# A hybrid attention, convolution and mixture-of-experts step: the output bias b2 added ahead of the expert loop, tail tables loaded later, residual products split, first two experts peeled

### What does this kernel compute?

```python
def moe(x, router_w, router_b, w1, b1, w2, b2):
    logits = x @ router_w + router_b
    top_vals, top_idx = lax.top_k(logits, 4)
    gates = softmax(top_vals)
    ...                       # rows sorted by expert, in blocks
    h = x_pad[tok] @ w1[e] + b1[e]
    y = clamped_swiglu(h) @ w2[e] + b2[e]
    ...                       # each row times its gate, added to its token
xp = xp + mo[:256]; xs = xs + mo[256:]
y = rms_norm(x, final_norm_g)
```

### What does the change do?

- b2 is added once for all tokens, ahead of the loop: VectorE forms a table Gg (token by expert, the gate or zero), TensorE turns it into four copies in four groups of 32 partitions, ScalarE copies it to SBUF (GT), and six products of 32 rows add GT times b2 to the PSUM banks of the tokens. b2 is loaded four times instead of twice. The two b2 products of each block go; the first w2 product of a block starts the sum.
- The tables for the tail (final_norm_g twice, and selection tables; 1 MB) are asked for after the first `turn_x`, not after the rows are stored; VectorE waits for them inside the loop.
- The identity products of the residual are split: those of tile 0 go ahead of the rank products, those of tile 1 stay behind them.
- Block counts are written after the tables; on TensorE the first two experts are written out ahead of the loop, so that their counts are read before the wait for the first gathered rows.

```diff
@@ sync
-            for n in range(2):
-                sp.dma_start(b2q[E * n:E * n + E, :], b2[0, :, 512 * n:512 * n + 512]).then_inc(b2_in, 16)
+            for q in range(4):
+                n = q % 2
+                sp.dma_start(b2q[E * q:E * q + E, :], b2[0, :, 512 * n:512 * n + 512]).then_inc(b2_in, 16)
             for i in range(NT):
                 sp.wait_ge(h_out[i], 16)
+            sp.wait_ge(xtp_ready, 1)
             sp.dma_start(gfin, final_norm_g.partition_broadcast(P)).then_inc(tail_in, 16)
@@ scalar
+            act.wait_ge(S["gt_tp"], 1)
+            act.copy(GT, PS[:, MIX, 0:TPAD]).then_inc(S["gt_ok"], 1)
             act.wait_ge(S["tab_ok"], 5)
@@ tensor
             mm(PS[:, 0, 0:E * (NT + 1)], ones, cum[:, :, :].rearrange("p i e -> p (i e)"), start=True, stop=False, skip_group_check=True)
+            def residual(i):
+                for n in range(2):
+                    last = mm(PS[:, OB[i][n], :], ident, X[:, i, 512 * n:512 * n + 512], start=True, stop=True)
+                return last
+            residual(0)
             pe.wait_ge(S["m_ok"], 2)
...
-            for i in range(2):
-                for n in range(2):
-                    last = mm(PS[:, OB[i][n], :], ident, X[:, i, 512 * n:512 * n + 512], start=True, stop=True)
-            last.then_inc(S["res_done"], 1)
-            keep_clock(2, MIX)
+            residual(1).then_inc(S["res_done"], 1)
+            keep_clock(3, MIX)
...
             last.then_inc(S["tab_done"], 1)
-            pe.wait_ge(b2_in, 32)
+            pe.wait_ge(S["g_ok"], 1)
+            for i in range(NT):
+                for q in range(4):
+                    last = mm(PS[E * q:E * q + E, MIX, P * i:P * i + P], Gg[:, i, :], ident, start=True, stop=True)
+            last.then_inc(S["gt_tp"], 1)
+            pe.wait_ge(S["gt_ok"], 1)
+            pe.wait_ge(b2_in, 16 * 4)
+            for q in range(4):
+                i, n = q // 2, q % 2
+                rows32 = slice(E * q, E * q + E)
+                mm(PS[:, OB[i][n], :], GT[rows32, P * i:P * i + P], b2q[rows32, :], start=False, stop=True, skip_group_check=True)
+            for n in range(2):
+                rows32 = slice(E * n, E * n + E)
+                mm(PS[64 * n:64 * n + 64, LATE, :], GT[rows32, PROMPT:TOK], b2q[rows32, :], start=False, stop=True,
+                   skip_group_check=True)
             pe.wait_ge(S["tab_ok"], 5)
-            pe.wait_ge(xg_ready, 16)
-            turn_x()
-            with pe.Fori(0, E // 2) as i:
-                for u in range(2):
-                    nblk = pe.value_load(...)
-                    at = pe.value_load(...)
+            def expert(i, u, first=False):
+                e = 2 * i + u
+                nblk, at = (pe.value_load(...) for ...)
+                if first:
+                    pe.wait_ge(xg_ready, 16)
+                    turn_x()
+                with pe.Fori(0, nblk) as b:
...
                     combine(range(3)).then_inc(combined, 1)
-                    for n in range(2):
-                        rows32 = slice(E * n, E * n + E)
-                        mm(PS[64 * n:64 * n + 64, MIX, :], sel[rows32, :], b2q[rows32, :], start=True, stop=False)
...
                                 last = mm(PS[64 * n:64 * n + 64, MIX, :], hT[:, s, h, :], w2buf[:, 4 * h + s, 512 * n:512 * n + 512],
-                                          start=False, stop=(s == 3 and h == 1))
+                                          start=(s == 0 and h == 0), stop=(s == 3 and h == 1))
...
+            for u in range(2):
+                expert(0, u, first=(u == 0))
+            with pe.Fori(1, E // 2) as i:
+                for u in range(2):
+                    expert(i, u)
@@ vector
-            v.tensor_scalar(cnt_i[0:1, 0:E], nb[0:1, :], MAGIC, None, ALU.subtract).then_inc(S["tab_ok"], 1)
-            v.tensor_scalar(cnt_i[0:1, E:2 * E], back_first[0:1, :], -1.0, None, ALU.mult).then_inc(S["tab_ok"], 1)
-            v.tensor_copy(cnt_i[0:1, 2 * E:2 * E + 1], inc[0:1, E - 1:E]).then_inc(S["tab_ok"], 1)
+            own(v.tensor_tensor(tmp4, oh, bc(ge.rearrange("p i k -> p k i"), E), ALU.mult))
+            v.tensor_reduce(Gg, tmp4[:, :, :, :].rearrange("p k i e -> p i e k"), AX.X, ALU.add).then_inc(S["g_ok"], 1)
+            dve.wait_ge(S["g_ok"], 1)
             dve.wait_ge(S["tab_done"], 1)
...
             v.tensor_copy(ttab[:, 0:MAXB], PS[:, 1, 0:MAXB]).then_inc(S["tab_ok"], 1)
+            v.tensor_scalar(cnt_i[0:1, 0:E], nb[0:1, :], MAGIC, None, ALU.subtract).then_inc(S["tab_ok"], 1)
+            v.tensor_scalar(cnt_i[0:1, E:2 * E], back_first[0:1, :], -1.0, None, ALU.mult).then_inc(S["tab_ok"], 1)
+            v.tensor_copy(cnt_i[0:1, 2 * E:2 * E + 1], inc[0:1, E - 1:E]).then_inc(S["tab_ok"], 1)
...
             gain_x()
-            dve.wait_ge(tail_in, 16 * 4)
             with dve.Fori(0, E) as e:
...
+                    dve.wait_ge(tail_in, 16 * 4)
                     dve.wait_ge(combined, m + 1)
```

More of the change, by code:

```diff
@@ L227, in hybrid_step @@
         pos = XTf[:, 1056:1152].rearrange("p (i e) -> p i e", i=NT)
+        Gg = XTf[:, 1152:1248].rearrange("p (i e) -> p i e", i=NT)
         cum = XTf[:, 2600:2600 + (NT + 1) * E].rearrange("p (i e) -> p i e", i=NT + 1)
@@ L249, in hybrid_step @@
         pair = M1[:, 1920:2048]
-        b2q = hTr[0:2 * E, 0:4, :].rearrange("p k t -> p (k t)")
+        b2q = hTr[:, 0:4, :].rearrange("p k t -> p (k t)")
+        GT = M1[:, 2112:2112 + TPAD]
         PS = ctx.enter_context(nc.psum_tensor("PS", [P, 8, 512], F32))
@@ L270, in hybrid_step @@
                  "ct_tp ct_ok op_done x2_ok ssq2_ok var2_ok std2_ok h_ok h_tp hT_ok hT_used lg_done lgs_ok d_ok ge_ok m_ok g_ok rk_done an_ok "
-                 "res_done ohm_ok rhs_ok route_ok stab_ok tab_done tab_ok vec act pool").split()
+                 "res_done ohm_ok rhs_ok route_ok stab_ok tab_done tab_ok gt_tp gt_ok vec act pool").split()
         S = {n: sem(n) for n in names}
@@ L889, in _ @@
             last.then_inc(S["tab_done"], 1)
-            pe.wait_ge(b2_in, 32)
-            pe.wait_ge(S["tab_ok"], 5)
-            pe.wait_ge(xg_ready, 16)
-            turn_x()
-            with pe.Fori(0, E // 2) as i:
-                for u in range(2):
[L897 to L904, removed]
-                            for n in range(2):
[L906 to L922, removed]
-                            rows32 = slice(E * n, E * n + E)
-                            mm(PS[64 * n:64 * n + 64, MIX, :], sel[rows32, :], b2q[rows32, :], start=True, stop=False)
[L926 to L939, removed]
-                                              start=False, stop=(s == 3 and h == 1))
[L941 to L945, removed]
@@ new lines, in _ @@
+            for n in range(2):
+                rows32 = slice(E * n, E * n + E)
+                mm(PS[64 * n:64 * n + 64, LATE, :], GT[rows32, PROMPT:TOK], b2q[rows32, :], start=False, stop=True,
+                   skip_group_check=True)
+            pe.wait_ge(S["tab_ok"], 5)
+            def expert(i, u, first=False):
+                e = 2 * i + u
+                nblk, at = (pe.value_load(cnt_i[0:1, o + e:o + e + 1] if isinstance(i, int) else cnt_i[0:1, bass.ds(o + e, 1)],
+                                          min_val=lo, max_val=hi) for o, lo, hi in ((0, 1, XB + 1), (E, 0, MAXB - 3)))
+                if first:
+                    pe.wait_ge(xg_ready, 16)
+                    turn_x()
+                with pe.Fori(0, nblk) as b:
+                    m = at + b
+                    pe.wait_ge(sel_ready, 2 * i + u + 1)
+                    for s in range(2):
+                        if s == LIN:
+                            pe.wait_ge(xT_ready, m + 1)
+                        for n in range(2):
+                            rows32 = slice(E * (2 * s + n), E * (2 * s + n) + E)
+                            mm(PS[64 * n:64 * n + 64, s, :], sel[rows32, :], b1q[rows32, :], start=True, stop=False)
+                    for c in range(4):
+                        pe.wait_ge(w1_in[u][c], 16 * i + 16)
+                        for k in range(2):
+                            o = SLOTS * (4 * k + 2 * (c % 2) + c // 2)
+                            for s in range(2):
+                                for n in range(2):
+                                    q = 2048 * k + 1024 * s + 512 * n
+                                    last = mm(PS[64 * n:64 * n + 64, s, :], xTe[:, o:o + SLOTS],
+                                              w1buf[u][:, c, q:q + 512], start=False, stop=(c == 3 and k == 1))
+                        last.then_inc(w1_used[c], 1)
+                    pe.wait_ge(y_ready, m + 1)
+                    pe.wait_ge(back_ready, m + 1)
+                    combine(range(3)).then_inc(combined, 1)
+                    for c in range(2):
+                        pe.wait_ge(h_ready, 2 * m + c + 1)
+                        for s in range(2):
+                            o = 2 * c + s
```

(15 more changed lines are left out.)

### What does the profiler show before the change?

The page is one execution under the profiler, slowest core; times in us unless marked ns, Lnnn a source line. Parts: engine busy times, 40 slices in busy tenths (PEclk is TensorE's granted clock), DMA queues, the critical chain, the costliest instruction groups (busy, mean ns, idle before and its releaser), DMA issues.

```text
span 1143.5 us, 13563 instructions
## 1 busy us (share of the span) xinstructions
PE 1078.6 (94%) x4962; PEld 410.5 (36%) x4963; DVE 269.6 (24%) x717; ACT 161.3 (14%) x313; POOL 49.6 (4%) x88
## 2 busy tenths in 40 slices
PE   4996997999999999999999999999999999999997
PEld 4764453333333333333333333333333333333332
DVE  2999644111111111111111110111111111111112
ACT  3006321111111111111111110111111111111112
POOL 0100000000000000000000000000000000000000
PEclk9997997999999999999999999999999999999999
DMA  9835435999999959999999999999999999999994
GB/s 310 233 144 228 184 147 219 388 427 429 427 427 428 427 229 429 428 427 426 429 428 427 427 427 428 428 427 429 426 427 427 427 427 392 430 426 430 427 425 167
DMA packets 44074, 429.85 MB, mean 376 GB/s; under 512 B 6255, under 2 KB 13831, under 8 KB 19460
## 3 DMA queue, kind: packets, MB, share of 16 engines
q1 hardware_dynamic: 40588, 421.10, 88.7%
q0 software_dynamic: 3328, 8.17, 1.8%
q10 hardware_dynamic: 144, 0.39, 0.1%
HBM read 430.30 MB, written 4.62 MB: 380 GB/s over the span
## 4 chain that ended last, share of the span: by engine, by line
PE 61%; DMA 20%; issue 1%; ACT 1%; DVE 0%; SPq 0%; POOLq 0%
PE PS L915 29%; DMA W<-in_w_dram 20%; PE PS L939 19%; PE PS L638 4%; PE PS L634 2%; PE PS L907 2%; PE PS L924 2%; PE PS L627 2%; PE PS L930 1%; ACT XT L577 1%; DMA X<-h_rows,stab 0%; DVE WA L1287 0%; ACT WA L590 0%; SPq L303 0%; ACT XT L581 0%
## 5 line engine op out<-in xcount | busy, mean ns | idle before, releaser
L939 PE MATMUL PS<-W,XT 128*64 128x512 f32 x1056 | 247.4, 611 | 23.0 <-DMA W<-in_w_dram 15.5
L915 PE MATMUL PS<-WB,X 128*64 128x512 f32 x1088 | 237.2, 594 | 0.0
L915 PE MATMUL PS<-WA,X 128*64 128x512 f32 x1024 | 223.9, 595 | 0.0
L1262 DVE TENSOR_SCALAR X<-PS 128x512 f32<-128x512 f32 x33 | 22.8, 691 | 587.2 <-PE PS L915 587.2
L915 PEld LDWEIGHTS PS<-WB,X 128*64 128x64 f32 x1088 | 76.7, 137 | 159.4 <-issue 159.4
L939 PEld LDWEIGHTS PS<-W,XT 128*64 128x64 f32 x1056 | 76.2, 139 | 146.5 <-issue 124.4
L915 PEld LDWEIGHTS PS<-WA,X 128*64 128x64 f32 x1024 | 72.2, 137 | 151.3 <-issue 151.3
L574 ACT ACTIVATE X<-X 128x512 f32<-128x512 f32 x33 | 20.8, 630 | 462.3 <-DVE X L1262 462.3
L1250 DVE TENSOR_TENSOR X<-PS,par 128x512 f32<-128x512 f32 x34 | 23.5, 691 | 209.9 <-PE PS L627 209.9
L638 PE MATMUL PS<-XT 64*128 64x512 f32 x272 | 67.8, 616 | 0.0
L581 ACT COPY XT<-PS 128x512 f32<-128x512 f32 x33 | 19.3, 585 | 277.9 <-PE PS L939 277.9
(11 more groups left out here) (225 smaller groups left out, 582.7 us busy)
## 6 DMA issues: line engine op xcount, KB each, us to landing
WA<-in_w_dram SPq DMA_DIRECT2D x64, 2048.0 KB, 22.0
WB<-in_w_dram SPq DMA_DIRECT2D x64, 2048.0 KB, 22.5
W<-in_w_dram SPq DMA_DIRECT2D x64, 2048.0 KB, 18.3
WB<-in_w_in_dram SPq DMA_DIRECT2D x5, 1024.0 KB, 12.0
WB<-in_w_in_dram SPq DMA_DIRECT2D x1, 2048.0 KB, 14.5
W<-in_w_out_dram SPq DMA_DIRECT2D x2, 1024.0 KB, 10.0
W<-in_w_out_dram SPq DMA_DIRECT2D x1, 2048.0 KB, 7.8
h_rows<-M POOLq DMA_DIRECT2D x3, 512.0 KB, 3.0
```

The source lines that it names most:

```text
L915: last = mm(PS[64 * n:64 * n + 64, s, :], xTe[:, o:o + SLOTS], w1buf[u][:, c, q:q + 512], start=False, stop=(c == 3 and k == 1))
L939: last = mm(PS[64 * n:64 * n + 64, MIX, :], hT[:, s, h, :], w2buf[:, 4 * h + s, 512 * n:512 * n + 512], start=False, stop=(s == 3 and h == 1))
```

### How long did it take before?

| | before |
|---|---|
| median of 3 | 1146.22 us (1146.11 to 1147.03) |
| profiled execution: time / span | 1145.3 us / 1143.5 us |
| TensorE busy, share of the span | 1078.6 us (94%) |
| shares of the chain that ended last | PE 61%, DMA of W (w2) 20% |
| DMA rate in most slices of the loop | 427 to 429 GB/s |
| L915 (w1 products), L939 (w2 products), busy | 461.1 us, 247.4 us |
| L924 (b2 products), busy, 132 instructions | 35.4 us |
| L907 (b1 products), busy, 264 instructions | 36.9 us |

### Did it help?

Change in run time: -0.75%.

The changed kernel takes 1138.13 us (median of 4, 1136.78 to 1138.30) against 1146.16 us (median of 4): a ratio of 0.9925, 95% interval 0.9911 to 0.9938. It is faster by 8.0 us; 16 were forecast, and the time lies outside the range given.

The account below looks back on a forecast made before the run. Two near-equal limits bound the loop: TensorE at 27.8 us per block, the weight stream at 29.5 us per expert. Gains of 8 (expert with two blocks), 4 (end) and 3.5 (start), about 16 us, gave 1130 us, range 1126 to 1136.

Parts of the forecast that it names:

- Direction and start: Ahead of the loop: faster at chance 0.91; shorter first gather and quicker first b1 products start the loop sooner, gain 3.5 us.
- The 2 us expected beside the gather: First b1 products, 2.09 us before: counts read earlier and TensorE kept at work save some 2 us more.
- The expert with two blocks: Idle weight stream, 12.4 us: its release, behind eight b2 pairs, comes 8 us sooner, bytes ahead taking as long; gain 8.
- The end: Last w1 chunk and last block: TensorE closes up by 3.5 us and saves 1.0 behind it; gain 4 us.
- the slack: At the end: last w1 chunk lands near 1113 us, TensorE reaches it near 1116.3, so it can close up 3.5.
- The strongest way to slower: In the loop: stream alone sets it, TensorE's saving is all slack, start delayed 3 us: 1149 us; slower given chance 0.05.
- The delay at the start: Ahead of the loop, in the way to slower: new products ahead of the first turn delay it by 3 us.

### Why was the prediction half right?

**Direction and start: right.** The forecast was 3.5 us from an earlier start of the loop; the first request for weights in the loop comes 3.62 us sooner. The gather took 2.86 us instead of 4.62 (1.2 was forecast for that) but began 0.44 later; from its landing to the first w1 product it is 2.65 us instead of 4.32, and the first quarter of w1 takes 0.63 us less. The new products do fit into the gather's wait: the last b2 product ends at 190.07 us, the rows land at 191.05. The 2 us expected beside the gather, from counts read earlier and TensorE kept at work, came as 2.3, and little of it from the counts: with all experts back in the loop the first request came only 0.49 us later. What was not priced is how much TensorE's clock hangs on the moved tables. With the tables alone asked for early again, TensorE idled for 3.4 us ahead of the loop instead of 1.0 and then ran at a granted clock of 0.50; the loop's first request came 5.85 us later and the kernel took 1143.02 us: without that one line the change would have won 2.6 us. What the new b2 products, a third product that only keeps TensorE busy (`keep_clock(3)` for `keep_clock(2)` in the diff) and the split residual do for the clock was not run by itself.

**The expert with two blocks: the step that failed.** The weight stream stands idle at the expert with two blocks, as no weights are let go during its first block. The forecast said that the release which ends this "comes 8 us sooner while the bytes ahead take as long as before", because eight blocks without b2 lie ahead of it. The second half of that is a limit that I did not apply to the first. Eight blocks saved 9.74 us when the weights were made half as many bytes (time between the same two requests, 222.28 to 212.54 us). With whole weights they saved 1.55. TensorE can only run ahead by the weights that are there: an expert's bytes take 29.5 us, a block now takes 26.6, so the lead shrinks by 2.9 us per expert instead of 1.7, and it was used up in the sixth block, at 344 us, before the expert with two blocks. Then TensorE waited 7.2 us for w2, and ran one half of a block's w2 products at half speed behind a wait (5.35 us instead of 3.65). The idle stretch of the stream shrank by 1.6 us, from 12.4 to 10.8, not by 8. The bound stood in the trace of before. There, the last piece of w2 ahead of the idle stretch is asked for at 390.97 us and lands 22.9 us later, at 413.8, and the products on it start at 414.93:

```profile
L303 SPq DMA_DIRECT2D W<-in_w_dram x1: 333/333/333, 391.0 to 391.0; - x1
DMA to landing us min/median/max: 22.9/22.9/22.9
...
414.93 3.65 PE L939 MATMUL PS<-W,XT 128*64 128x512 f32 x16
```

So 1.1 us of lead were left at that place, where the same piece of the second block had landed 13.1 us ahead (asked for at 224.25 us, landed 10.9 us later, used at 248.21). That, and not 8, was there to be won; in the trace after, this piece lands another 0.5 us sooner after the first request, and the two make the 1.55 measured.

**The end: right mechanism, size off.** Forecast 4 us, measured 2.1. TensorE closes up to the last w1 chunk, as forecast: the trace after shows two waits for w1 there.

```profile
1096.92 7.09 PE L944 MATMUL PS<-WB,X 128*64 128x512 f32 x32
1105.21 3.65 PE L944 MATMUL PS<-WB,X 128*64 128x512 f32 x16 [1.20 <-DMA WB<-in_w_dram]
1110.10 3.65 PE L944 MATMUL PS<-WB,X 128*64 128x512 f32 x16 [1.23 <-DMA WB<-in_w_dram]
```

The mis-sized term is the slack, 3.5 us. I placed the landing of that chunk 9.8 us (the time of w2's bytes) before the place where the stream stops, and that time was right: in the trace of before the chunk lands at 1115.0 us and the last piece of w2 at 1124.7. But I had the stream stop at 1122.8, by the mean DMA share of a 5 us stretch, 1.9 us before its last piece lands. The chunk, asked for at 1078.94 us in the trace of before:

```profile
L297 SPq DMA_DIRECT2D WB<-in_w_dram x1: 430/430/430, 1078.9 to 1078.9; - x1
DMA to landing us min/median/max: 36.0/36.0/36.0
```

TensorE reached it near 1116.3 us, as forecast, so the slack was 1.4 us and not 3.5. Of this 0.9 came back (the last w1 products end at 1113.75 us instead of 1119.79, 6.0 sooner, where 5.2 had been won before), and the last block saves 1.2 behind it.

**The strongest way to slower** held that the stream sets the loop and that TensorE's saving is slack. The first half is the larger part of the truth: of about 40 us that b2 costs TensorE in 33 blocks (45.4 us between the two kernels when each loads half of its weights, 5 of them at the start), 3.7 came back behind the start. The delay at the start that it feared did not come.

**The main cause of the measured 8.0 us**: the loop, and with it the weight stream, starts 3.6 us sooner; the b2 products taken out of the blocks add 3.7 us (1.55 at the expert with two blocks, 2.1 at the end), and putting them back cost 3.5 us. These are 7.3 us, the whole gain of the profiled executions. Of the other 37 us or so that the blocks save, 24.9 turned into waits for w2 (15.5 to 40.4 us), 4.4 into waits for w1 (none before), and 7.8 into slower w2 products (busy time 247.4 to 255.2 us), which run at half clock behind some of the waits.

### What carries over to other kernels?

Where a weight stream and an engine run nearly level, a saving per block is worth about the lead that is left at the places where the stream itself stands still (here 1.1 us of lead and 1.55 us won, of 9.8 saved); read that lead, the landing of a load against the start of the products on it, before multiplying by blocks, and test it by halving the bytes. Take the end of the stream from the landing of its last piece, not from a mean DMA share. What shifts the start of the stream counted nearly in full here: look there first. An engine kept at work through a short wait can be worth as much as the work taken out of the loop: here the slow clock behind a longer wait cost 3.45 us, and the b2 products in the loop 3.5.

### What did the runs show of the hardware?

- The clock after a wait cost more than the added wait. With the tail tables asked for early again the gather landed 2.40 us later, and behind 3.4 us of idle time TensorE ran at 0.50 for about 8 us; the first block's w1 products took 16.06 us instead of 13.88, and the slow products together cost 3.45 us. Of this the Trainium skill, page "TensorE: Matmul & The Clock Gate", Part 1, says that the gate has two levels, 1.2 and 2.4 GHz; the traces agree, with stretches at 0.50 and at 1.00. The length of the last wait did not settle it: with b2 put back into the blocks one traced execution fell to 0.50 behind waits of 1.19 and 1.02 us, where the changed kernel stayed at 1.00 behind 0.83 and 1.02, and the kernel with all experts back in the loop behind 1.75, 1.15 and 1.38. Inside the loop of the kernel before, w2 products behind a wait of 1.13 us took 5.35 us (granted clock 0.58 from 870 to 872 us), and others behind 1.86 us took 3.65.
- The stream held 426 to 430 GB/s in most slices of the loop, hundreds of microseconds, on one core. The Trainium skill, page "DMA: Bandwidth & Descriptors", Specifications, gives 435 GB/s as the ceiling of the fabric; the traces agree with it as a bound.
- Four 32-row products in four row groups ran beside each other: eight instructions of 0.59 to 0.69 us each for the two prompt tiles took 1.14 us together, and four of 0.59 to 0.64 us in two groups for the sample tile 1.07 us.
